# Early modulation in four column quarters, and the first four projection tiles summed quarter by quarter, in a one-core transformer layer

## The chip, the cores and the metric

The kernel runs on one core of a Trainium2 chip. The metric is the time of one execution on the device, in microseconds. The engines that matter here are TensorE (PE in the rows: matrix products and transposes), VectorE (DVE), ScalarE (ACT), GpSimd (POOL), SyncE (SP, which issues every DMA of this kernel), and the 16 DMA engines. Each engine works through its own list of instructions in the order in which the program wrote them, and waits on semaphores where it needs another engine's result.

## What is computed

One layer over 256 latent and 256 context tokens of width 1024, all in float32. Cut to what the change touches:

```
def modulate(x, gain, shift, scale):
    return rms_norm(x, gain) * (1 + scale) + shift

mod = jax.nn.silu(c) @ w_ada[i] + b_ada[i]
mod_c = jax.nn.silu(c_ctx) @ w_ada[i] + b_ada[i]
sh1, sc1, g1, sh2, sc2, g2 = jnp.split(mod[:, None, :], 6, axis=-1)

h = modulate(x, norm1[i], sh1, sc1)
hc = modulate(ctx, norm1[i], sh1c, sc1c)
qr, kr, vr, gr, qa, ka, va, gate_r, gate_a = split_in_proj(h @ w_in[i])
```

Behind it come retention over four heads, attention over eight, three output projections, a second modulation, and a mixture of 32 experts (384 MB of expert weights are read).

## The kernel before

**Projections.** A projection by a weight matrix is made in chunks of 512 output columns. A chunk's weights (1024 rows) arrive as two halves of 512 rows, 1 MB each ("half", 2n and 2n+1 for chunk n). ScalarE rounds a half to `wh` (`split_high`, L683), VectorE puts the rest into `wl` (`split_low`, L955), each one pass over 128x2048 numbers. The activations h are held the same way, as hH and hL, contracted dimension on the partitions, in 8 blocks k of 128. A tile is 128 tokens by 512 columns; each block k adds three products to it (`three`, L1491 to L1493), 24 for a whole tile.

**The start.** The rows of x are normed and transposed into xT (16 transposes, L1573). Shift and scale of the first modulation are columns 0 to 2047 of silu(c) @ w_ada. They are made in two passes h = 0, 1, each for 512 columns of the shift and 512 of the scale: four blocks ("scale", h, k) of 1 MB, in two DMAs of 512 KB with 2 KB packets (`load`, L573), each multiplied by four products of 512 columns (`scale_block`, L1565). ScalarE copies the sum out of PSUM (`mod1`, L738), four pairs of small products turn it into columns on the partitions (("cols", h), L1602), VectorE adds bias and gain in three short steps, and then hH (`high_rows`, L692) and hL (`low_rows`, L1039, L1033) of four blocks k are written. A first product waits for the first hL.

**The four open tiles.** `OPEN` lists the first four tiles: two of chunk 0 (qa) and two of chunk 1 (qr). After ("cols", 0) TensorE adds blocks 0 to 3 of each (`half_tile`, 12 products a tile), with three of the scale blocks of the second pass in between; then it transposes the context rows ("cT"), does the last scale block and ("cols", 1), and each tile's blocks 4 to 7. When the first of them is whole, ScalarE copies it (q_raw, L765), and a run of steps follows on both engines: squares, rotary steps (L1065, L1071), norm, the splits of the next chunk (L683 twice, L955 twice), the same for the second tile, the modulation of the context (L778, eight steps), and the rotary steps of the two qr tiles. The second tile of the vr chunk (vr 0, 3) reuses a bank that the last of these reads.

**What sets the order.** `psum_plan` lists all tiles in TensorE's order with the engine that reads each; ScalarE and VectorE walk the same list. `units` is the order in which SyncE issues the weight loads, `RING_START` and `RING` say into which of eight 8 KB places (raw0 to raw7) each goes. A load waits until its place's last user is done: a scale block's place is released by that block's products. SyncE issues strictly in order.

**The rest.** After the projections the experts' weights stream through nine places of 2 MB, 192 blocks, with 16 KB packets.

Of the kernel before, what the change touches and what calls it, by code (L numbers as in the profile page):

```python
# [4 lines left out]
P = 128  # L5
# [93 lines left out]
def psum_plan():  # L99
# [12 lines left out]
    plan += [(("cT", j), "act" if j % 2 else "dve") for j in range(4)] + [(("scale", 1), "act"), (("cols", 1), "dve")]  # L112
# [64 lines left out]
def bank_plan():  # L177

    first = {("xT", 0): 0, ("xT", 1): 1, ("xT", 2): 2, ("xT", 3): 3, ("scale", 0): 4, ("cols", 0): 5,
             ("cT", 0): 2, ("cT", 1): 3, ("cT", 2): 2, ("cT", 3): 3, ("scale", 1): 4, ("cols", 1): 5,  # L180
             OPEN[0]: 6, OPEN[1]: 7, OPEN[2]: 0, OPEN[3]: 1}
# [20 lines left out]
def hybrid_block(nc, x, ctx_in, norm2, w_ada, w_in, decay_f, decay_b, q_norm,  # L202
# [4 lines left out]
    with stack:  # L207
# [24 lines left out]
        mod1 = at("mod1", F + 32, [P, 2, CW])  # L232
# [325 lines left out]
        def _(sp):  # L558
            def load(n):
# [7 lines left out]
                elif unit[0] == "scale":  # L567
                    _, h, k = unit
                    dst = raw[s][:].rearrange("p (k c) n -> p k c n", c=2)
                    for kp in range(2):  # L570
                        src = w_ada[0, (2 * k + kp) * P:(2 * k + kp + 1) * P, 0:2 * D] \
                            .rearrange("p (c b n) -> p c b n", c=2, b=2)[:, :, h, :]
                        sp.dma_start(dst[:, kp], src).then_inc(raw_in[s], 16)  # L573
# [10 lines left out]
            for n in range(6):  # L584
                load(n)
            sp.dma_start(rows[:, 0:2, :], ctx_in[0].rearrange("(t p) d -> p t d", p=P)).then_inc(in_context, 16)
            for n in range(6, 11):
                load(n)
# [4 lines left out]
            load(11)  # L593
# [80 lines left out]
        def _(act):  # L674
# [13 lines left out]
            def high_rows(h):  # L688

                was_read(act, ("cols", h))  # L690
                for k in range(4 * h, 4 * h + 4):
# [22 lines left out]
            for n, (name, reader) in enumerate(PLAN):  # L714
# [20 lines left out]
                elif kind == "scale":  # L735
                    split_high(name[1])
                    full(act, name)
                    done(act.activation(mod1[:, name[1], :], bank_of(name)[:], ACT.Copy))  # L738
# [4 lines left out]
                elif name == ("cols", 0):  # L743
                    high_rows(0)
                    split_high(2)
# [5 lines left out]
                elif name == ("cols", 1):  # L751
                    high_rows(1)
                    split_high(3)
# [194 lines left out]
        def _(dve):  # L948
# [79 lines left out]
            def low_rows(h):  # L1028
# [7 lines left out]
                for k in range(4 * h, 4 * h + 4):  # L1036
# [4 lines left out]
                    if k % 4:  # L1041
                        rest(k - 1)
                rest(4 * h + 3)
# [40 lines left out]
            for n, (name, reader) in enumerate(PLAN):  # L1084
# [19 lines left out]
                elif kind == "cols":  # L1104

                    h = name[1]
                    ks = slice(4 * h, 4 * h + 4)
                    split_low(h)
                    full(dve, name)
                    m = bank_of(name)[:, 0:16].rearrange("p (k c s) -> p k c s", c=2, s=2)  # L1110

                    def both(i):
                        return cols_in[:, i, ks].unsqueeze(2).broadcast_to([P, 4, 2])
# [7 lines left out]
                    was_read(dve, ("xT", 3))  # L1121
                    if h == 0:
                        low_rows(0)
# [3 lines left out]
                    else:  # L1127
                        low_rows(1)
# [334 lines left out]
        def _(pe):  # L1463
# [83 lines left out]
            def half_tile(name, h):  # L1547
# [3 lines left out]
                halves(2 * n + h)  # L1551
                for k in range(4 * h, 4 * h + 4):
# [5 lines left out]
            def scale_block(h, k):  # L1558

                s = unit_landed(pe, ("scale", h, k))  # L1560
                w = raw[s][:].rearrange("p (k c) n -> p k c n", c=2)
                for kp in range(2):
# [406 lines left out]
```

## Time and profile before

| | us |
|---|---|
| median of three runs | 1462.74 |
| lowest, highest | 1461.19, 1462.89 |
| the profiled execution, its own time | 1460.53 |
| its span, first to last instruction | 1458.7 |

1.8 us of the profiled execution lie around its span, and it is 2.2 us below the median. In the span TensorE is busy for 1377.7 us, VectorE for 512.6, ScalarE for 326.3, GpSimd for 64.3. A row of the timeline gives start, length, engine, line, operation, the tile written and those read, the number of merged instructions, and in brackets how long the engine had been idle and for whom. TensorE's records overlap by their tails, so the spacing of starts is its pace. A float32 product has two records, a product of rounded numbers (L1491 to L1493) one.

### The profile page before, as it was taken

What the parts mean: (1) busy time and instruction counts of PE and PEld (TensorE: products, weight loads), DVE (VectorE), ACT (ScalarE), POOL (GpSimd) and SP (SyncE); (2) the same over time, 40 slices, a digit from 0 to 9 for tenths busy, and PEclk for the clock granted to TensorE, in tenths of its full rate; (3) what the DMA queues carried; (4) which work ended last, traced back from release to release, by engine and by line L of the source; (5) the groups of instructions that cost most, each with busy time, mean ns of one, the idle gap of its engine ahead of it and who ended that gap; (6) DMA issues with size and microseconds to landing.
All of it is one profiled execution on the core that took longest, in us unless ns stands there. A gap on an engine that the chain in (4) does not pass through costs nothing.

```text
span 1458.7 us, 16587 instructions
## 1 busy us (share of the span) xinstructions
PE 1377.7 (94%) x6322; PEld 727.8 (50%) x6322; DVE 512.6 (35%) x978; ACT 326.3 (22%) x535; POOL 64.3 (4%) x43
## 2 busy tenths in 40 slices
PE   5899999999999999999999999989899898999997
PEld 3588677878788863334343433333343342333332
DVE  3655545545577732222213112221221222112212
ACT  4644755424444321001010101001010010100000
POOL 0140033003000000000000000000000000000000
PEclk9999999999999999999999999999999999999999
DMA  9813311234678899999999999999999999999996
GB/s 359 310 58 115 116 58 67 108 140 162 215 272 298 348 383 378 390 428 429 428 428 428 428 430 428 429 427 429 430 428 429 428 428 430 428 429 429 426 427 285
DMA packets 67037, 491.75 MB, mean 337 GB/s; under 512 B 6000, under 2 KB 6640, under 8 KB 40080
## 3 DMA queue, kind: packets, MB, share of 16 engines
q1 hardware_dynamic: 66992, 491.14, 82.1%
q8 instruction: 29, 0.48, 0.1%
q14 instruction: 16, 0.13, 0.0%
HBM read 490.07 MB, written 1.05 MB: 337 GB/s over the span
## 4 chain that ended last, share of the span: by engine, by line
PE 67%; DMA 28%; DVE 2%; ACT 1%; issue 1%; SPq 1%; DVEq 0%; ACTq 0%
PE bank L1797 18%; DMA wx<-in_w_exp_in 16%; DMA wx<-in_w_exp_out 11%; PE bank L1815 9%; PE bank L1491 8%; PE bank L1493 8%; PE bank L1492 8%; PE bank L1774 3%; PE bank L1844 3%; PE bank L1668 2%; PE bank L1573 2%; PE bank L1826 2%; PE bank L1644 1%; PE bank L1656 1%; PE bank L1631 1%
## 5 line engine op out<-in xcount | busy, mean ns | idle before, releaser
L1797 PE MATMUL bank<-wx,xg 128*64 128x512 f32 x2048 | 464.4, 597 | 29.1 <-DMA wx<-in_w_exp_in 27.0
L1797 PEld LDWEIGHTS bank<-wx,xg 128*64 128x64 f32 x2048 | 141.2, 137 | 314.1 <-issue 289.8
L1815 PE MATMUL bank<-wx,act_t 128*64 128x512 f32 x992 | 230.4, 599 | 17.0 <-DMA wx<-in_w_exp_out 16.9
L1491 PE MATMUL bank<-wh,hH 128*128 128x512 f32 x416 | 173.0, 416 | 5.0 <-DVE hL L1033 4.1
L1493 PE MATMUL bank<-wh,hL 128*128 128x512 f32 x416 | 163.9, 394 | 0.0
L1492 PE MATMUL bank<-wl,hH 128*128 128x512 f32 x416 | 163.8, 394 | 0.0
L923 ACT ACTIVATE a_sb<-bank 128x512 f32<-128x512 f32 x32 | 19.1, 597 | 610.4 <-PE bank L1797 610.4
L1815 PEld LDWEIGHTS bank<-wx,act_t 128*64 128x64 f32 x992 | 68.0, 136 | 142.3 <-issue 139.0
L955 DVE TENSOR_TENSOR wl<-raw,wh 128x2048 fp32r<-128x2048 f32 x54 | 123.1, 2314 | 39.0 <-ACT wh L683 39.0
L1409 DVE COPY a_sb<-bank 128x512 f32<-128x512 f32 x32 | 22.1, 692 | 251.0 <-PE bank L1797 251.0
L683 ACT ACTIVATE wh<-raw 128x2048 fp32r<-128x2048 f32 x54 | 100.6, 1907 | 38.3 <-PE bank L1493 32.0
L1403 DVE COPY spreadT<-bank 128x256 f32<-128x256 f32 x32 | 13.6, 424 | 230.9 <-PE bank L1834 230.9
L1491 PEld LDWEIGHTS bank<-wh,hH 128*128 128x128 f32 x416 | 79.3, 191 | 25.6 <-issue 8.7
L1492 PEld LDWEIGHTS bank<-wl,hH 128*128 128x128 f32 x416 | 79.3, 191 | 19.5 <-issue 3.8
L1493 PEld LDWEIGHTS bank<-wh,hL 128*128 128x128 f32 x416 | 79.2, 190 | 17.1
L1343 DVE TENSOR_TENSOR gate<-bank,b_cols 128x256 f32<-128x256 f32 x64 | 24.2, 419 | 163.8 <-PE bank L1826 163.8
L1844 PE MATMUL bank<-out,spreadT 64*128 64x512 f32 x256 | 63.9, 616 | 0.9 <-DVE out L1372 0.9
L1774 PEld LDWEIGHTS bank<-onehot,u 128*128 128x128 f32 x320 | 51.6, 196 | 24.3 <-issue 21.9
L1774 PE MATMUL bank<-onehot,u 128*128 128x192 f32 x320 | 62.0, 337 | 0.0
L933 ACT ACTIVATE sig<-gate 128x512 f32<-128x512 f32 x32 | 20.2, 630 | 135.6 <-DVE gate L1350 135.6
L907 ACT ACTIVATE xg<-bank,shift 128x192 f32<-128x192 f32 x80 | 29.2, 417 | 86.6 <-PE bank L1774 86.6
L1826 PEld LDWEIGHTS bank<-ident,a_sb 128*128 128x128 f32 x256 | 33.3, 210 | 26.9 <-issue 25.2
(239 smaller groups left out, 1162.7 us busy)
## 6 DMA issues: line engine op xcount, KB each, us to landing
wx<-in_w_exp_in SPq DMA_DIRECT2D x128, 2048.0 KB, 37.1
wx<-in_w_exp_out SPq DMA_DIRECT2D x62, 2048.0 KB, 37.2
raw<-in_w_in SPq DMA_DIRECT2D x38, 1024.0 KB, 7.8
raw<-in_w_ada SPq DMA_DIRECT2D x16, 1024.0 KB, 5.0
raw<-in_w_ada SPq DMA_DIRECT2D x16, 512.0 KB, 12.0
raw<-in_w_ret_o SPq DMA_DIRECT2D x8, 1024.0 KB, 8.4
raw<-in_w_attn_o SPq DMA_DIRECT2D x4, 1024.0 KB, 8.9
raw<-in_w_out SPq DMA_DIRECT2D x4, 1024.0 KB, 7.7
```

The source lines that it names most:

```text
L683: act.activation(wh[n % 4][:], raw[s][:], ACT.Copy).then_inc(h_ready, 1)
L907: act.activation(xg[:, n, :, :].rearrange("p e c -> p (e c)"), banks[7][:, k * WIDTH:(k + 1) * WIDTH], ACT.Identity, bias=shift2[:, n:n + ...
L955: dve.tensor_tensor(wl[s][:], raw[s][:], wh[n % 4][:].bitcast(f32), ALU.subtract) \
L1491: pe.matmul(ps[:], hi, wh[wslot][:, kk, :], start=start, stop=False)
L1492: pe.matmul(ps[:], hi, wl[lslot][:, kk, :], start=False, stop=False)
L1493: return pe.matmul(ps[:], lo, wh[wslot][:, kk, :], start=False, stop=stop)
L1573: last = pe.transpose(ps[0:src.shape[1], j * src.shape[0]:(j + 1) * src.shape[0]], src, ident[0:src.shape[0], 0:src.shape[0]])
L1774: last = pe.matmul(banks[7][:, k * WIDTH:(k + 1) * WIDTH], u2[:, t, feature(KB // PARTS * part + k)], onehot[:, t, :, :].rearrange("p e c ...
L1797: last = pe.matmul(banks[4 + c][half * HALF:(half + 1) * HALF, :], xg[:, k, place_in_trio(u), :], wx[slot_of(m)][:, at_:at_ + CW], start=k ...
L1815: last = pe.matmul(banks[6][half * HALF:(half + 1) * HALF, :], acts[:, 4 * c + s, :], wx[slot_of(m)][:, s * D + half * CW:s * D + (half + ...
L1826: ins = pe.transpose(banks[4 + kk // 4][:, (kk % 4) * P:(kk % 4 + 1) * P], pairs[:, kk // 4, :, kk % 4], ident[:])
L1844: ins = pe.matmul(banks[2 * t + half][:], spreadT[rows_, t * P:(t + 1) * P], out2[rows_, :], start=False, stop=stop, skip_group_check=True)
```

## The change

The two passes of the early modulation become four, ("scale", q) and ("cols", q), each for 256 columns of the shift and 256 of the scale. A pass has two blocks of 1 MB, each loaded by four DMAs of 256 KB with 1 KB packets, and multiplied by eight products of 256 columns. A pass modulates two blocks k. After ("cols", q) for q = 0, 1, 2 TensorE adds blocks 2q and 2q+1 to all four open tiles (`quarter_tile`, six products a tile); the last quarter finishes them one by one. All products of a pass stand together, and none stands between the open tiles any more. The loads come as pass 0, half 0, half 2, context rows, pass 1, half 1, half 3, pass 2, small tables, pass 3. The splits of halves 0 and 2 now both stand behind the modulation of pass 0, those of halves 1 and 3 behind that of pass 1.

```diff
-    out = [("scale", 0, 0), ("scale", 0, 1), ("scale", 0, 2), ("half", 0), ("scale", 0, 3), ("half", 2)]
-    out += [("scale", 1, k) for k in range(3)] + [("half", 1), ("scale", 1, 3), ("half", 3)]
+    out = [("scale", 0, 0), ("scale", 0, 1), ("half", 0), ("half", 2), ("scale", 1, 0), ("scale", 1, 1)]
+    out += [("half", 1), ("half", 3)] + [("scale", q, k) for q in (2, 3) for k in range(2)]
...
-RING_START, RING = (0, 1, 2, 3, 4, 5, 6, 7, 0, 2, 1, 4), (6, 7, 0, 1, 3, 2, 5, 4)
+RING_START, RING = (0, 1, 2, 6, 4, 5, 3, 7, 0, 1, 4, 5), (0, 1, 4, 5, 2, 3, 6, 7)
...
-TRANSFERS = [2 if u[0] == "scale" else 1 for u in UNITS]
+TRANSFERS = [4 if u[0] == "scale" else 1 for u in UNITS]
...
-                _, h, k = unit
-                return (scale_used, 3 * h + k + 1) if k < 3 else (psum_full, TILE_AT[("scale", h)] + 1)
+                _, q, k = unit
+                return (psum_full, TILE_AT[("scale", q)] + 1) if k else (scale_used, q + 1)
...
+                    for kk in range(4):
+                        src = w_ada[0, (4 * k + kk) * P:(4 * k + kk + 1) * P, 0:2 * D] \
+                            .rearrange("p (c b n) -> p c b n", c=2, b=4)[:, :, q, :]
+                        sp.dma_start(dst[:, kk], src).then_inc(raw_in[s], 16)
...
                 elif kind == "scale":
-                    split_high(name[1])
                     full(act, name)
-                    done(act.activation(mod1[:, name[1], :], bank_of(name)[:], ACT.Copy))
+                    done(act.activation(mod1[:, name[1], :], bank_of(name)[:, 0:2 * P], ACT.Copy))
...
                 elif name == ("cols", 0):
                     high_rows(0)
+                    split_high(0)
                     split_high(2)
...
-                elif name == ("cols", 1):
-                    high_rows(1)
-                    split_high(3)
+                elif kind == "cols":
+                    high_rows(name[1])
+                    if name[1] == 1:
+                        split_high(1)
+                        split_high(3)
...
                     h = name[1]
-                    ks = slice(4 * h, 4 * h + 4)
-                    split_low(h)
+                    ks = slice(2 * h, 2 * h + 2)
                     full(dve, name)
...
+                    low_rows(h)
                     if h == 0:
-                        low_rows(0)
+                        split_low(0)
                         split_low(2)
                         dve.wait_ge(squares, 4)
                         norm_rows(4, 0)
-                    else:
-                        low_rows(1)
+                    elif h == 1:
+                        split_low(1)
                         split_low(3)
...
-                    if name[1] == 0:
-                        for n_, other in enumerate(OPEN):
-                            start_tile(other)
-                            half_tile(other, 0)
-                            if n_ == 2:
-                                start_tile(("scale", 1))
-                                scale_block(1, 0)
-                        scale_block(1, 1)
-                        scale_block(1, 2)
+                    if name[1] < 3:
+                        for other in OPEN:
+                            if name[1] == 0:
+                                start_tile(other)
+                            quarter_tile(other, name[1])
                 elif name in OPEN:
-                    tile(name, lambda ps: half_tile(name, 1))
+                    tile(name, lambda ps: quarter_tile(name, 3))
```

On ScalarE, before, behind the last copies of xT: raw_52 is half 0 in its place, raw_54 is half 2, mod_74 is `mod1`.

```order
L733 ACTIVATE xT<-bank 128x2x256 [waits psum_full] x2
L683 ACTIVATE wh_65<-raw_52 128x2048 [waits raw_in3]
L738 ACTIVATE mod_74<-bank 128x512 [waits psum_full]
L692 ACTIVATE hH<-xT,shift_170,scale_169 128x256 [waits psum_read_by_dve]
L692 ACTIVATE hH<-xT,shift_170,scale_169 128x256 x3
L683 ACTIVATE wh_67<-raw_54 128x2048 [waits raw_in5]
```

The same place on ScalarE in the changed kernel: raw_51 is half 0, raw_55 is half 2.

```order
L737 ACTIVATE xT<-bank 128x2x256 [waits psum_full] x2
L741 ACTIVATE mod_74<-bank 128x256 [waits psum_full]
L696 ACTIVATE hH<-xT,shift_170,scale_169 128x256 [waits psum_read_by_dve]
L696 ACTIVATE hH<-xT,shift_170,scale_169 128x256
L687 ACTIVATE wh_65<-raw_51 128x2048 [waits raw_in2]
L687 ACTIVATE wh_67<-raw_55 128x2048 [waits raw_in6]
```

The split of half 0 moved from ahead of the copy of the scale sum to behind the modulated rows.

On TensorE, before, at the second pass: behind the context transposes come the last scale block, the columns, and the first tile's blocks 4 to 7 (its last two products of a block stand left out here).

```order
L1573 MATMUL bank<-ident,rows 128x128 x3
L1565 MATMUL bank<-raw_50,silu_c 32x512 [waits raw_in1]
L1565 MATMUL bank<-raw_50,silu_c 32x512 x3
L1602 MATMUL bank<-sel,mod_74 128x4 [waits psum_read_by_dve,psum_read_by_act]
L1602 MATMUL bank<-sel,mod_74 128x4 x3
L1491 MATMUL bank<-wh_66,hH 128x512 [waits h_split,low_half_ready]
```

The changed kernel's TensorE at its second pass; the same group of rows stands there for passes 2 and 3 too, behind 24 products each.

```order
L1579 MATMUL bank<-ident,rows 128x128 x3
L1571 MATMUL bank<-raw_53,silu_c 32x256 [waits raw_in4,psum_read_by_act,silu_c_ready]
L1571 MATMUL bank<-raw_53,silu_c 32x256 x7
L1571 MATMUL bank<-raw_54,silu_c 32x256 [waits raw_in5]
L1571 MATMUL bank<-raw_54,silu_c 32x256 x7
L1606 MATMUL bank<-sel,mod_74 128x4 [waits psum_read_by_dve,psum_read_by_act]
L1606 MATMUL bank<-sel,mod_74 128x4
L1497 MATMUL bank<-wh_65,hH 128x512 [waits h_split,low_half_ready]
```

Where before one wait for a copy of the sum and for new rows of h stood between open products, there are now three.

## Rows read from the trace of the kernel before

**Rows 1.** The page: span, and the chain that ended last by engine.

```profile
span 1458.7 us, 16587 instructions
...
PE 67%; DMA 28%; DVE 2%; ACT 1%; issue 1%; SPq 1%; DVEq 0%; ACTq 0%
```

**Rows 2.** Stretch, length, busy us (count) by engine, granted clock, DMA share, GB/s.

```profile
75.00:200.00 125.00, 123.17 (x546) 96.93 (x545) 67.63 (x123) 67.97 (x124) 27.19 (x14) 1.00 0.24 85
...
420.00:520.00 100.00, 99.61 (x475) 81.72 (x473) 70.86 (x62) 41.83 (x43) 0.00 (x0) 0.98 0.84 319
...
600.00:1000.00 400.00, 387.88 (x1809) 147.66 (x1805) 94.07 (x253) 31.20 (x68) 0.00 (x0) 1.00 1.01 428
```

**Rows 3.** The same view, stretches of the first 75 us.

```profile
5.00:20.00 15.00, 6.97 (x40) 4.04 (x40) 4.11 (x10) 6.78 (x9) 0.00 (x0) 1.00 1.05 388
25.10:30.90 5.80, 5.80 (x14) 4.54 (x15) 4.52 (x10) 4.84 (x8) 0.00 (x0) 0.50 1.05 387
31.10:36.20 5.10, 5.10 (x23) 3.94 (x21) 1.42 (x2) 0.00 (x0) 0.00 (x0) 1.00 1.06 388
...
51.10:54.80 3.70, 3.70 (x9) 2.92 (x10) 2.78 (x6) 2.60 (x3) 0.00 (x0) 0.50 1.03 379
...
70.00:74.10 4.10, 1.31 (x8) 0.84 (x8) 3.93 (x8) 4.10 (x7) 4.10 (x6) 1.00 0.40 154
```

**Rows 4.** Timeline of TensorE, 12 to 26 us.

```profile
12.52 3.65 PE L1573 MATMUL bank<-ident,rows 128*128 128x128 f32 x16 [12.52 <-DVE rows L1049]
16.09 3.40 PE L1565 MATMUL bank<-raw,silu_c 128*32 128x512 f32 x24
20.30 1.06 PE L1565 MATMUL bank<-raw,silu_c 128*32 128x512 f32 x8 [0.81 <-DMA raw<-in_w_ada]
22.08 1.06 PE L1602 MATMUL bank<-sel,mod 128*128 128x4 f32 x8 [0.72 <-ACT mod L738]
25.05 0.77 PE L1491 MATMUL bank<-wh,hH 128*128 128x512 f32 x1 [1.91 <-DVE hL L1033]
```

**Rows 5.** Timeline of ScalarE and of VectorE, 16 to 26 us.

```profile
17.57 1.91 ACT L683 ACTIVATE wh<-raw 128x2048 fp32r<-128x2048 f32 x1 [0.77 <-DMA raw<-in_w_in]
21.43 0.60 ACT L738 ACTIVATE mod<-bank 128x512 f32<-128x512 f32 x1 [1.96 <-PE bank L1565]
23.78 2.08 ACT L692 ACTIVATE hH<-xT,shift,scale 128x256 fp32r<-128x256 f32 x4 [1.75 <-DVE shift L1118]
...
19.51 2.29 DVE L955 TENSOR_TENSOR wl<-raw,wh 128x2048 fp32r<-128x2048 f32 x1 [3.47 <-ACT wh L683]
```

**Rows 6.** Timeline of TensorE, 40 to 52 us.

```profile
40.16 1.92 PE L1565 MATMUL bank<-raw,silu_c 128*32 128x512 f32 x16
42.02 1.09 PE L1573 MATMUL bank<-ident,rows 128*128 128x128 f32 x8
...
44.48 1.07 PE L1565 MATMUL bank<-raw,silu_c 128*32 128x512 f32 x8
...
51.09 0.76 PE L1491 MATMUL bank<-wh,hH 128*128 128x512 f32 x1 [2.21 <-DVE hL L1033]
```

**Rows 7.** Timelines of ScalarE, of VectorE and of TensorE, 54 to 75 us.

```profile
55.91 0.60 ACT L765 ACTIVATE q_raw<-bank 128x512 f32<-128x512 f32 x1 [2.22 <-PE bank L1493]
...
59.11 3.70 ACT L683 ACTIVATE wh<-raw 128x2048 fp32r<-128x2048 f32 x2
...
61.04 4.49 DVE L955 TENSOR_TENSOR wl<-raw,wh 128x2048 fp32r<-128x2048 f32 x2 [0.31 <-ACT wh L683]
...
74.17 0.50 PE L1491 MATMUL bank<-wh,hH 128*128 128x512 f32 x1 [0.86 <-DVE roped L1071]
```

**Rows 8.** SyncE's issues, and DMA issues with count, KB, median us to landing.

```profile
2.62 3.12 SPq L573 DMA_DIRECT2D raw<-in_w_ada  x6
...
raw<-in_w_ada SPq DMA_DIRECT2D x16, 512.0 KB, 12.0
...
out<-x SPq DMA_DIRECT2D x2, 256.0 KB, 3.4
```

More of the change, by code:

```diff
@@ L111, in psum_plan @@
     plan = [(("xT", j), "act" if j % 2 else "dve") for j in range(4)] + [(("scale", 0), "act"), (("cols", 0), "dve")]
-    plan += [(("cT", j), "act" if j % 2 else "dve") for j in range(4)] + [(("scale", 1), "act"), (("cols", 1), "dve")]
+    plan += [(("cT", j), "act" if j % 2 else "dve") for j in range(4)]
+    for q in range(1, 4):
+        plan += [(("scale", q), "act"), (("cols", q), "dve")]
     reader = {"qr": "dve", "kr": "dve", "vr": "act", "gr": "dve", "qa": "act", "ka": "act",
@@ L583, in _ @@
             sp.dma_start(sel[:], consts[:, C_SEL:C_SEL + 8]).then_inc(in_ident, 16)
-            for n in range(6):
+            for n in range(4):
                 load(n)
             sp.dma_start(rows[:, 0:2, :], ctx_in[0].rearrange("(t p) d -> p t d", p=P)).then_inc(in_context, 16)
-            for n in range(6, 11):
+            for n in range(4, 10):
                 load(n)
@@ L592, in _ @@
             sp.dma_start(gains[:, 1, :], k_norm[0:1, :].broadcast_to([P, AD])).then_inc(in_rope_a, 16)
-            load(11)
+            for n in range(10, 12):
+                load(n)
             sp.dma_start(rope_r[:], consts[:, C_ROPER:C_ROPER + 1024]
@@ L690, in high_rows @@
                 was_read(act, ("cols", h))
-                for k in range(4 * h, 4 * h + 4):
+                for k in range(2 * h, 2 * h + 2):
                     act.activation(hH[:, k, CTX:], xT[:, k, CTX:], ACT.Identity, scale=scale1[:, k, 0:1],
@@ L1034, in rest @@
                         .then_inc(h_split, 1)
-                for k in range(4 * h, 4 * h + 4):
+                for k in range(2 * h, 2 * h + 2):
                     if k >= 2:
@@ L1545, in first_gather, with quarter_tile @@
                     last.then_inc(x_full, 1)
-            def half_tile(name, h):
+            def quarter_tile(name, q):
                 _, w, c_, t = name
                 n, cols = CHUNK_OF[(w, c_)], slice(t * P, (t + 1) * P)
-                halves(2 * n + h)
-                for k in range(4 * h, 4 * h + 4):
+                halves(2 * n + q // 2)
+                for k in range(2 * q, 2 * q + 2):
                     if name == OPEN[0]:
@@ L1556, in half_tile, with scale_block @@
                 return last
[L1558 to L1562, printed above, removed]
+            def scale_block(q, k):
+                s = unit_landed(pe, ("scale", q, k))
+                w = raw[s][:].rearrange("p a (c n) -> p a c n", c=2)
+                for kk in range(4):
                     for c in range(2):
-                        g_ = 2 * kp + c
-                        last = pe.matmul(bank_of(("scale", h))[32 * g_:32 * g_ + 32, :], silu_c[:, 2 * k + kp, :], w[:, kp, c, :],
-                                         start=k == 0, stop=k == 3)
-                if k < 3:
+                        g_ = 2 * (kk % 2) + c
+                        last = pe.matmul(bank_of(("scale", q))[32 * g_:32 * g_ + 32, 0:2 * P], silu_c[:, 4 * k + kk, :],
+                                         w[:, kk, c, :], start=k == 0 and kk < 2, stop=k == 1 and kk >= 2)
+                if k == 0:
                     last.then_inc(scale_used, 1)
@@ L1586, in _ @@
                                                     for k in range(2) for t in range(2)]))
-                elif name == ("scale", 0):
+                elif kind == "scale":
                     pe.wait_ge(silu_ready, 1)
-                    tile(name, lambda ps: [scale_block(0, k) for k in range(4)][-1])
-                elif name == ("scale", 1):
-                    tile(name, lambda ps: scale_block(1, 3))
+                    tile(name, lambda ps: [scale_block(name[1], k) for k in range(2)][-1])
                 elif kind == "ada":
@@ L1600, in emit @@
                     def emit(ps):
-                        for b in range(4):
+                        for b in range(2):
                             last = pe.matmul(ps[:, 4 * b:4 * b + 4], mod1[:, name[1], b * P:(b + 1) * P], sel[:, 0:4],
```

19 lines of the change are left out of this document (8 added, 11 removed).

## The prediction

> **What bounds the kernel now.** I read the chain of waits first: two thirds of the span are TensorE, a quarter DMA [rows 1]. The stretches say where: from 75 to 200 us TensorE is busy 123.2 of 125 us, from 420 to 520 us 99.6 of 100, and from 600 us the expert weights run at 428 GB/s with a DMA share of 1.01 [rows 2]. So TensorE's list sets when the projections end, which frees the places for the expert stream, which then runs at its own rate to the end. Whatever moves the start of TensorE's closed stretch at 74.17 us [rows 7] moves all behind it by as much. The question is what the change does to the first 74 us. There TensorE has three holes: to 25.05 us, waiting for the first hL [rows 4]; from 45.55 (44.48 + 1.07) to 51.09, the same wait for the second pass [rows 6]; and 70.0 to 74.1, where it is busy 1.31 of 4.10 us behind VectorE [rows 3]. After the first two its clock is granted at 0.50 (1.2 GHz) for a while, after the third it is not [rows 3].
>
> **What the loads allow.** Bytes are the same. In the start the DMA engines move 388 GB/s in 2 KB packets [rows 3], in the expert stream 428 in 16 KB packets [rows 2]. Per engine that is 84.5 ns and 612 ns a packet; on a straight line through both a 1 KB packet takes 47 ns, an estimated 349 GB/s, 0.6 us more for a pass of 2.1 MB. Before, the last block of pass 0 was waited for until 20.30 us, with 6.36 MB ahead and in it [rows 4]. In the changed kernel pass 0 is complete after 3.22 MB: 20.3 - 3.14/0.388 + 0.6 = 12.8 us. Going on so: half 0 at 15.5, half 2 at 18.2, context 20.9, pass 1 at 26.9, halves 1 and 3 at 29.6 and 32.3, pass 2 at 38.3, tables 39.4, pass 3 at 45.4. SyncE issues 16 more DMAs; at 0.52 us each (3.12/6) [rows 8] four of them cover 1 MB in 2.1 us, under the 2.9 us that it takes to move. Pass 3 waits for places that the products of pass 1 release, near 37 us below, which leaves its landing at about 46. Each load comes 3 us or more before its use below, so I cost the loads at nothing. Bounds: below nothing there is no gain, since no wait for a load is on the new path; above, 1 KB packets at half the rate of 2 KB ones land pass 0 at 17.6 us, 1.5 us behind TensorE's readiness at 16.1.
>
> One rule speaks against the change. The row shows sixteen DMAs of 512 KB in flight together at 388 GB/s, each 12.0 us from issue to landing [rows 3, 8]. The Trainium skill, page "DMA: Bandwidth & Descriptors", section "Bandwidth", says to batch a DMA to 1 MiB or more for three quarters of peak; by that page's fit of 2.0 us plus the bytes a 256 KB DMA would take 2.6 us, an estimate, and a pass of eight 21 us if they ran singly. This trace, where smaller DMAs than the page asks for overlap at near the same rate, does not bear that out.
>
> **The new path, step by step**, on the profiled execution's own scale.
> 1. The transposes end at 16.1 us as before [rows 4]. A pass's products are half as wide and twice as many per block: as much array work as two blocks now, which at full clock took 1.92 us [rows 6]. In the first pass they run partly in the stretch where three blocks took 3.40 [rows 4], so 2.3: end at 18.4.
> 2. Before, from the end of the sum (21.36) to the first product (25.05) went 3.69 us: copy 0.60, columns 1.06, short steps, first rows [rows 4, 5]. With half the width I take the copy at 0.38 (between 0.30, by columns alone, and 0.60) and the columns at 0.53: 2.9 us, bounds 2.6 and 3.7.
> 3. For pass 0 that is not the end. ScalarE now does two hH rows (2.08/2 = 1.04), and only then the split of half 0 (1.91), which before ran under the wait for loads at 17.57; VectorE's half follows (2.29) [rows 5]. Rows can start 1.67 us behind 18.4 (2.42 before, less 0.75): 20.1 + 1.0 + 1.9 + 2.3 = 25.4. The 4 us by which the modulation is earlier are lost to the split, and the first product moves by +0.3.
> 4. 24 products: 13 at 0.43 until 31 us (14 in 5.8 us), 11 at 0.23 (23 in 5.1) [rows 3]: 33.5. Context transposes 2.5 (42.02 to 44.48) [rows 6]: 36.0. VectorE and ScalarE have the context's norm ready near 30.
> 5. Three times: products of a pass 1.9, hole 2.9; between them 24 products 5.5 (24 x 0.23). 36.0 + 4.8 = 40.8; 46.3; 51.1; 56.6; 61.4. The splits of halves 1 and 3 (8.4 us on two engines that overlap by half) end near 47, before pass 2 needs VectorE.
> 6. Open tile 0 needs six more products, 1.4, and its copy starts at 62.9, where before it started at 55.91 [rows 7]: **+7.0 us**. Of it 4.1 are 18 products of the other open tiles that now stand ahead of it (78 against 60), the rest the holes (8.7 against 5.5), more scale products in that stretch (1.7), less the 1.8 of slow clock that stands in before's figure.
> 7. From that copy to 74.17 are 18.3 us, mostly VectorE and ScalarE: splits 3.70 and 4.49 (59.11, 61.04), rotary steps, context rows [rows 7]. The order of those steps is unchanged and they hang on tile 0, so the 18.3 stay. TensorE has fewer products to fill them with and just waits longer. Nothing is won back behind.
>
> **The clock.** Slow stretches cost before: 5.8 us with 14 products at 0.41 instead of 0.22, 2.7; and 3.7 us with 9, 1.7 [rows 3]. The hole in [rows 4] was 3.69 us with 1.06 of small work and was followed by 0.50; the one in [rows 3] was 4.1 with 1.31 and was not. The new ones, 2.9 with 0.53, lie by these. I take two of three as followed by a slow stretch, at the nearer price (products follow at once) of 1.7 to 1.8: **+3.6**. Bounds: none, 0; all three at 2.7, 8.1.
>
> Sum: 7.0 + 3.6 = +10.6. On the profiled execution 1460.53 + 10.6 = 1471.1; on the median, which is 2.2 above it, **1473.3 us**.
>
> **Rivals.**
> - No hole costs clock: the new holes are shorter than both that did. +7.0, and if the first slow stretch goes as well, 2.6 less: 1467.1 to 1469.7. For it: 4.1 us held in [rows 3].
> - All three do, or the small widths save nothing (holes 3.7, +2.4): +13 to +15.4, 1475.7 to 1478.1.
> - On the other side, TensorE's own sum decides: if the 18.3 us behind tile 0 shrink, since ScalarE and VectorE have their splits behind them by 47 us and need wait for nobody, the +7.0 vanish in them. Place: the copy of tile 0 to the second vr tile. TensorE's own work there is 42 products and three transposes, about 11 us; the rival holds if the other engines need under 11.3 instead of 18.3. Its price by TensorE's holes: 8.7 + 0.3 + 1.7 of scale products, less 5.5, 1.8 and the 2.8 at 70: +0.6, or -2.0 with the first slow stretch gone: 1460.7 to 1463.3. Against it: both engines are near full in that stretch, ScalarE 4.10 of 4.10, VectorE 3.93 [rows 3].
> - DMAs run singly. A lone DMA of 256 KB took 3.4 us (a store) [rows 8]; eight make 27 us a pass, four passes 109, the tiles end some 60 us later, 1520. The page's rule on small DMAs above is this case. Against it, 388 GB/s [rows 3].
>
> **How the numbers follow.** Forecast (one or two slow stretches, +8.5 to +12.6) 0.50; no clock cost 0.22; the dear case 0.14; TensorE's sum 0.07; DMAs singly 0.01; 0.06 for what I do not see, half of it a gain. The range from 1466.5 to 1479 takes in the first three. A measurement can tell 0.2%, 2.9 us: the third rival is mostly "same" (0.07), a gain by more 0.03, slower 0.90.
>
> **What would show it.** First product of tile 0 near 25.4 us behind VectorE's split, not a DMA; three holes of about 2.9 us that end on hL; q_raw's first copy near 63 to 67 us; the second vr tile 18.3 us behind it; loads never waited for. I am wrong if a block waits on its DMA, if the stretch behind tile 0 is shorter than 18.3, or if the holes are under 2.

## The result and the profile after

| | before | changed |
|---|---|---|
| median of five runs each, same chip, us | 1462.57 | 1478.45 |
| lowest, highest | 1460.39, 1462.89 | 1476.17, 1480.01 |
| profiled execution, its own time | 1460.53 | 1478.45 |
| span | 1458.7 | 1476.4 |

The ratio is 1.0112 (95% interval 1.0100 to 1.0123): 15.9 us slower between the medians, where 10.6 were forecast. Between the two profiled executions it is 17.9, as that of the kernel before lies 2.0 us under the median in this table and that of the changed kernel on it. The chain is nearly what it was [rows 1]; below is the page of the changed kernel.

```profile
span 1476.4 us, 16749 instructions
...
PE 67%; DMA 27%; DVE 3%; ACT 1%; issue 1%; SPq 0%; DVEq 0%; ACTq 0%
```

TensorE's timeline, 16 to 66 us, without the open tiles' products that waited for nothing; columns as in [rows 4].

```profile
16.30 2.27 PE L1571 MATMUL bank<-raw,silu_c 128*32 128x256 f32 x32
...
25.59 0.80 PE L1497 MATMUL bank<-wh,hH 128*128 128x512 f32 x1 [5.90 <-DVE wl L961]
33.55 1.03 PE L1579 MATMUL bank<-ident,rows 128*128 128x128 f32 x8
...
35.96 1.93 PE L1571 MATMUL bank<-raw,silu_c 128*32 128x256 f32 x32
...
41.55 0.76 PE L1497 MATMUL bank<-wh,hH 128*128 128x512 f32 x1 [2.55 <-DVE hL L1039]
48.51 1.93 PE L1571 MATMUL bank<-raw,silu_c 128*32 128x256 f32 x32
...
53.46 0.47 PE L1497 MATMUL bank<-wh,hH 128*128 128x512 f32 x1 [1.90 <-DVE hL L1039]
60.73 1.93 PE L1571 MATMUL bank<-raw,silu_c 128*32 128x256 f32 x32
...
65.68 0.76 PE L1497 MATMUL bank<-wh,hH 128*128 128x512 f32 x1 [1.90 <-DVE hL L1039]
```

Everything the change was to do is there: the first pass's products are done at 18.57 us (16.30 + 2.27), before at 21.36 [rows 4]. But the first product comes at 25.59 instead of 25.05, and it waited 5.90 us for VectorE's split of half 0, not for the modulation. Then come three holes instead of one. No row of TensorE in this stretch waits for a load.

ScalarE's timeline of the changed kernel, at the first pass and at the copy of open tile 0 (55.91 before, [rows 7]).

```profile
18.65 0.38 ACT L741 ACTIVATE mod<-bank 128x256 f32<-128x256 f32 x1 [1.64 <-PE bank L1571]
20.32 1.09 ACT L696 ACTIVATE hH<-xT,shift,scale 128x256 fp32r<-128x256 f32 x2 [1.29 <-DVE shift L1123]
21.32 3.69 ACT L687 ACTIVATE wh<-raw 128x2048 fp32r<-128x2048 f32 x2
...
68.61 0.60 ACT L771 ACTIVATE q_raw<-bank 128x512 f32<-128x512 f32 x1 [3.12 <-PE bank L1499]
```

VectorE's timeline behind the first, the second and the third pass; then GpSimd's at the second.

```profile
23.24 4.50 DVE L961 TENSOR_TENSOR wl<-raw,wh 128x2048 fp32r<-128x2048 f32 x2 [1.30 <-ACT wh L687]
...
39.63 1.18 DVE L1045 TENSOR_SCALAR modulated<-xT,scale,shift 128x256 f32<-128x256 f32 x2
40.73 1.54 DVE L1039 TENSOR_TENSOR hL<-modulated,hH 128x256 fp32r<-128x256 f32 x2
...
52.18 0.73 DVE L1045 TENSOR_SCALAR modulated<-xT,scale,shift 128x256 f32<-128x256 f32 x2
52.88 0.92 DVE L1039 TENSOR_TENSOR hL<-modulated,hH 128x256 fp32r<-128x256 f32 x2
```

```profile
39.48 0.72 POOL L1437 TENSOR_TENSOR turns<-rope_a,gains 128x256 f32<-128x256 f32 x1 [38.55 <-DMA gains<-in_attn_k_norm]
40.16 0.96 POOL L1443 TENSOR_TENSOR turns<-rope_a,gains 128x128 f32<-128x128 f32 x2
```

The same four steps of VectorE took 2.72 us beside GpSimd's and 1.65 without them; that is why the hole before 41.55 is 0.6 us longer than the other two, the first of the two hL steps being what it waits for.

Stretches of the changed kernel: start and end, length, busy us (count) of PE, PEld, DVE, ACT and POOL, granted clock, DMA share, GB/s.

```profile
5.00:20.00 15.00, 6.45 (x52) 4.80 (x52) 3.86 (x11) 5.25 (x9) 0.00 (x0) 1.00 1.06 375
24.20:31.00 6.80, 5.41 (x13) 4.30 (x14) 5.68 (x9) 3.09 (x6) 0.00 (x0) 0.52 1.07 377
41.20:44.60 3.40, 3.05 (x8) 2.46 (x9) 3.12 (x3) 3.13 (x2) 1.81 (x3) 0.54 1.01 325
54.90:58.20 3.30, 3.30 (x10) 2.61 (x9) 0.00 (x0) 0.00 (x0) 0.00 (x0) 0.53 0.53 199
65.10:71.90 6.80, 6.22 (x15) 4.96 (x16) 3.17 (x8) 2.41 (x12) 0.00 (x0) 0.52 0.57 217
85.60:92.30 6.70, 6.30 (x17) 4.75 (x17) 6.63 (x6) 3.63 (x5) 5.54 (x5) 0.51 0.00 0
```

After each of the three holes the clock was granted at about 0.50 for a while (1.2 of 2.4 GHz), and once more behind the wait that ends on the second vr tile, where the kernel before ran at full clock ([rows 7]: 0.50 us for its first product, below 0.80). TensorE's timeline there:

```profile
86.86 0.80 PE L1497 MATMUL bank<-wh,hH 128*128 128x512 f32 x1 [0.40 <-DVE roped L1077]
87.46 0.63 PE L1498 MATMUL bank<-wl,hH 128*128 128x512 f32 x1
```

**Where the 17.7 us between the spans of the two profiled executions are.** Tile 0's copy is 12.7 us later (68.61 against 55.91). The second vr tile is later by the same 12.7 (86.86 against 74.17), and its first twelve products took 5.3 us (86.86 to 92.15) instead of 2.9. That makes 15.1. The first product of attention's probabilities with va (L1644) starts at 175.9 against 160.7, 15.2 later. A further 1.2 us appear before the first expert product (549.8 against 533.4) and 1.3 within the expert stage.

### The profile page after: what moved, and what is told of

Read it like the earlier page. It is cut to its first block, busy times and chain, and to the rows that moved or that the text cites. A ratio compares the mean times of both kernels' runs of the same rounds, so it can differ in the third digit from the quotient of the medians.

```text
span 1476.4 us, 16749 instructions
## 1 busy us (share of the span) xinstructions
PE 1384.5 (94%) x6386; PEld 734.3 (50%) x6386; DVE 515.6 (35%) x984; ACT 326.9 (22%) x537; POOL 64.7 (4%) x43
## 4 chain that ended last, share of the span: by engine, by line
PE 67%; DMA 27%; DVE 3%; ACT 1%; issue 1%; SPq 0%; DVEq 0%; ACTq 0%
PE bank L1797 18%; DMA wx<-in_w_exp_in 16%; DMA wx<-in_w_exp_out 11%; PE bank L1815 9%; PE bank L1497 8%; PE bank L1499 8%; PE bank L1498 8%; PE bank L1774 3%; PE bank L1844 2%; PE bank L1668 2%; PE bank L1579 2%; PE bank L1826 1%; PE bank L1644 1%; PE bank L1656 1%; PE bank L1631 1%
```

## The experiments

Each kernel ran beside the kernel before on the same chip; three chips gave medians for the kernel before of 1462.4 (18 runs), 1462.21 (27) and 1462.02 (17). Ratios are to that. Each experiment has one trace, of one execution.

### The split of half 0 back ahead of the modulation

Done to the changed kernel, on ScalarE and in the same way on VectorE:

```diff
                 elif kind == "scale":
+                    if name[1] == 0:
+                        split_high(0)
                     full(act, name)
...
                 elif name == ("cols", 0):
                     high_rows(0)
-                    split_high(0)
                     split_high(2)
```

> The changed kernel with the split of half 0 put back ahead of the copy of pass 0's sum, on ScalarE and VectorE. Theory (path through the split): the split runs while pass 0's products run (half 0 should be in by 15.5 us), VectorE's half ends near 21.3 us, the first hL near 23, so the first open product comes near 23.1 instead of 25.6 us and everything behind moves by 2.5: about 1476 us, 1473 if the shorter first hole also keeps the clock at full. Rival (the first product is held by the rows or by a load, not by the split): first product still at 25 us or later, time that of the changed kernel, 1478.5.

Measured: 1472.22 us (1470.62 to 1472.66), ratio 1.0064 (1.0051 to 1.0077). TensorE's first open product, and ScalarE's copy of tile 0:

```profile
22.60 0.77 PE L1499 MATMUL bank<-wh,hH 128*128 128x512 f32 x1 [2.69 <-DVE hL L1040]
```

```profile
62.63 0.60 ACT L772 ACTIVATE q_raw<-bank 128x512 f32<-128x512 f32 x1 [1.98 <-PE bank L1501]
```

The first product is 3.0 us earlier and again waits for hL: step 3's reading, that the split eats the earlier modulation, is shown. The copy is 6.0 us earlier, more than the 3.0. Of the rest 0.6 us are the hole behind pass 1, which has the length of the other two here, as GpSimd's steps fall behind it. What is left is clock: the 24 products behind pass 2 ran at full clock (5.66 us against 7.27), and from the last pass's first product (60.83) to the copy it took 1.8 us here and 2.9 in the changed kernel. The holes of passes 2 and 3 were as long as there.

### Products of open tiles inside the holes

TensorE's order becomes: a tile's quarter, the sum of the next pass, another tile's quarter, the columns of that pass, two more quarters. `open_quarter` adds a quarter's six products to a tile, and starts the tile if the quarter is the first. As in the changed kernel, tile 0 is whole after 78 products.

```diff
+                    if name[1]:
+                        open_quarter(OPEN[2 if name[1] == 1 else 1], name[1] - 1)
...
-                    if name[1] < 3:
-                        for other in OPEN:
-                            if name[1] == 0:
-                                start_tile(other)
-                            quarter_tile(other, name[1])
+                    q = name[1]
+                    if q:
+                        for other in OPEN[3 if q == 1 else 2:]:
+                            open_quarter(other, q - 1)
+                    if q < 3:
+                        for other in OPEN[:1 if q else 2]:
+                            open_quarter(other, q)
```

> The changed kernel with TensorE's order alone altered: the products and the columns of pass q+1 stand between the open tiles of quarter q (tile, sum of q+1, tile, columns of q+1, two tiles), so that copy, columns and first rows run under open products. Theory (three holes of 3 to 3.7 us between the quarters, and the slow stretches behind them, are the main loss): the holes shrink to under 0.5 us each, tile 0's copy moves from 68.6 to near 56 us, total 1464 to 1467 us. Rival (the loads of the later passes bind once the holes are gone, pass 3 landing near 46 us): a wait on a DMA of the ada weights takes their place and the total stays above 1472. Rival (ScalarE or VectorE bind with their splits): the holes end on the split instead, above 1472.

Measured: 1466.82 us (1465.56 to 1473.04), 1.0038 (1.0024 to 1.0051). First products behind passes 1 and 2, the copy of tile 0, and the stretch between:

```profile
38.64 0.48 PE L1497 MATMUL bank<-wh,hH 128*128 128x512 f32 x1 [0.39 <-DVE hL L1039]
...
47.80 0.47 PE L1497 MATMUL bank<-wh,hH 128*128 128x512 f32 x1 [0.86 <-DVE hL L1039]
```

```profile
57.50 0.60 ACT L771 ACTIVATE q_raw<-bank 128x512 f32<-128x512 f32 x1 [2.54 <-PE bank L1499]
```

```profile
30.60:75.00 44.40, 37.12 (x245) 26.63 (x243) 28.22 (x53) 25.42 (x54) 10.04 (x11) 1.00 0.91 318
```

The same work with the holes filled by useful products: the waits for hL fall from 2.55 and 1.90 to 0.39 and 0.86, the third is gone, the clock stays at 1.00 for 44 us, and the copy is 11.1 us earlier. Of the loss of 15.9 us 11.5 are gone. So most of what the finer division cost lay in its holes and the clock behind them. Even without them it gains nothing: 4.4 us are still lost.

### Tile 0 alone ahead of the last pass

Quarter 2 is done for open tile 0 only; the other three take quarters 2 and 3 together.

```diff
-                        for other in OPEN:
+                        for other in OPEN[:1 if name[1] == 2 else 4]:
...
                 elif name in OPEN:
+                    if name != OPEN[0]:
+                        quarter_tile(name, 2)
                     tile(name, lambda ps: quarter_tile(name, 3))
```

> The changed kernel with quarter 2 added to tile 0 alone and the other three open tiles taking quarters 2 and 3 together, so that 60 instead of 78 products stand ahead of tile 0's end. Theory (what counts is when tile 0 is whole, as the 18.3 us behind it are VectorE's and ScalarE's): its copy comes 4.1 us or more earlier, near 62 to 64 us, the run to the second vr tile stays 18.3 us, total 1471 to 1474 us. Rival (TensorE's own sum decides): TensorE only moves work, total 1478 us.

Measured: median 1480.03 us (1472.24 to 1482.74), 1.0114 (1.0095 to 1.0134). The profiled execution took 1472.38. TensorE's last pass in it, and the copy of tile 0:

```profile
54.17 3.44 PE L1571 MATMUL bank<-raw,silu_c 128*32 128x256 f32 x32
...
60.63 0.71 PE L1497 MATMUL bank<-wh,hH 128*128 128x512 f32 x1 [1.90 <-DVE hL L1039]
```

```profile
63.51 0.60 ACT L771 ACTIVATE q_raw<-bank 128x512 f32<-128x512 f32 x1 [3.06 <-PE bank L1499]
```

The copy moved as expected (63.51), so the 18 products ahead of tile 0 do stand in the path of the traced execution. The expected median of 1471 to 1474 was missed; the rival's 1478 is nearer, and against the changed kernel (1.0112) nothing is gained. Two of six executions took 1472 us at a mean granted clock of 0.990 and 0.991, the other four 1479 to 1483 at 0.983 to 0.985. Where those four had their slower clock no trace shows, so that stays open. In the trace, of one of the two at 1472, the clock already fell behind the six products that now stand between the last two holes: the last pass took 3.44 us there, 1.93 in the changed kernel.

### The loads alone, in the kernel before

Each 512 KB DMA of the early weights becomes two of 256 KB with 1 KB packets, nothing else changes.

```diff
-                        sp.dma_start(dst[:, kp], src).then_inc(raw_in[s], 16)
+                        for n_ in range(2):
+                            sp.dma_start(dst[:, kp, :, 256 * n_:256 * n_ + 256], src[:, :, 256 * n_:256 * n_ + 256]) \
+                                .then_inc(raw_in[s], 16)
```

> The kernel before with nothing altered but its early modulation loads: each DMA of 512 KB in 2 KB packets becomes two of 256 KB in 1 KB packets. Its pass 0 waits for the last load at 20.3 us, so a slower stream shows at once. Theory (47 ns for a 1 KB packet): 4.2 MB take 1.2 us more, total 1463.8 us, DMA rate near 350 GB/s in the first 20 us. Rival (small DMAs or packets go at half rate): 8 us or more later, above 1470. Rival (no cost): 1462.6.

Measured: 1462.62 us (1461.36 to 1465.56), 1.0003 (0.9994 to 1.0012). The block that was waited for until 20.30 [rows 4]:

```profile
21.64 1.06 PE L1567 MATMUL bank<-raw,silu_c 128*32 128x512 f32 x8 [2.34 <-DMA raw<-in_w_ada]
```

This block came 1.3 us later, but the traced execution is the slowest of eleven (1465.56), and the median has not moved: the interval leaves at most 1.8 us. So the size of the DMAs explains little or none of the 15.9. It is not free either. The rate between 5 and 20 us:

```profile
5.00:20.00 15.00, 6.85 (x40) 4.04 (x40) 3.62 (x9) 6.26 (x9) 0.00 (x0) 1.00 1.07 357
```

That is 357 GB/s, near the prediction's estimate of 349 for 1 KB packets. The kernel before had 388 [rows 3], but the traces of its four variants below, all with 512 KB DMAs, had 372 to 380. The Trainium skill, page "DMA: Bandwidth & Descriptors", section "Bandwidth", asks for 1 MiB and more in a DMA. With many DMAs in flight this case shows a smaller price for ignoring that: 4 to 8% of the rate for halving 512 KB.

### Unused products in the holes of the changed kernel

Seven products of the identity with itself follow the columns of passes 1 to 3. Their result is not used; they only keep TensorE busy.

```diff
                     tile(name, emit)
+                    if name[1]:
+                        was_read(pe, ("cT", 2))
+                        for n_ in range(7):
+                            pe.matmul(banks[2][:, 0:P], ident[:], ident[:], start=True, stop=True)
```

> The changed kernel with seven products of the identity by itself (128 columns each, into a bank that is read no more, result unused) behind the columns of passes 1, 2 and 3, so that TensorE has work in the holes while it waits for the first hL. Nothing else moves. Theory (the holes cost their own length and, beside it, slow stretches behind them: 24 + 24 + 6 products partly at 0.43 instead of 0.23 us, about 4.4 us in the profile of the changed kernel): the holes stay as long, the stretches at 0.50 behind them go, total 1473 to 1475 us. Rival (the clock costs nothing that the rest does not absorb): 1478 us.

Measured: 1470.24 us (1469.28 to 1473.19), 1.0061 (1.0047 to 1.0076), 8.2 below the changed kernel, or 7.9 if each is taken against the kernel before beside it. The unused products and the first real ones behind them; the copy of tile 0; the clock:

```profile
38.18 1.81 PE L1613 MATMUL bank<-ident 128*128 128x128 f32 x14
40.22 0.47 PE L1497 MATMUL bank<-wh,hH 128*128 128x512 f32 x1 [0.23 <-DVE hL L1039]
...
50.80 0.47 PE L1497 MATMUL bank<-wh,hH 128*128 128x512 f32 x1 [0.23 <-DVE hL L1039]
...
61.37 0.47 PE L1497 MATMUL bank<-wh,hH 128*128 128x512 f32 x1 [0.24 <-DVE hL L1039]
```

```profile
63.03 0.60 ACT L771 ACTIVATE q_raw<-bank 128x512 f32<-128x512 f32 x1 [1.85 <-PE bank L1499]
```

```profile
30.00:80.00 50.00, 41.79 (x286) 31.66 (x285) 27.13 (x52) 24.91 (x53) 10.66 (x10) 1.00 0.84 285
```

This is the cleanest separation of the two terms. The dependencies are unchanged (each hole still ends on hL, 3.0 us behind its sum), and the clock behind them stays full: from one hole to the next the 24 products take 5.63 us (50.80 less 40.22, less the 4.95 of a pass and its hole), and the last six up to the copy 1.66. In the changed kernel they took 6.96, 7.27 and 2.93, so the slow clock cost 1.3, 1.6 and 1.3 us there, 4.2 in all. The copy is 5.6 us earlier. The other 1.3 come from elsewhere: pass 1 began 0.7 us earlier in this execution (35.27), and its hole is 0.6 shorter, GpSimd's steps having come later. At the second vr tile a slow stretch is left here too, 1.0 us cheaper. The rest of the gain, about 2 us between the two spans, lies behind it and was not traced to a place.

### Both repairs together

The edits of the first two experiments in one kernel.

> The changed kernel with both the early split of half 0 and the pipelined order of TensorE. Theory (the first hole, 2.5 us, and the three holes are independent terms): first open product near 23 us, tile 0's copy near 54 to 55 us, total 1462 to 1464 us, so about the kernel before. Rival (the context's norm or pass 3 bind once both are gone): the gain over the pipelined order alone is under 1 us, 1466 us.

Measured: 1466.44 us (1463.62 to 1470.65), 1.003 (1.002 to 1.0041), not distinguishable from the second experiment's 1466.82. TensorE's context transposes:

```profile
29.14 3.64 PE L1587 MATMUL bank<-ident,rows 128*128 128x128 f32 x16 [1.99 <-DVE rows L1056]
```

The first product again starts at 22.59, but the context rows, normed by VectorE behind its two splits, are now what TensorE waits for, and the copy of tile 0, at 57.37, is only 0.1 us earlier than in the second experiment. That is the rival's time. One cause removed uncovered the next wait.

### The kernel before with its second pass reordered

The first experiment's finding turned on the kernel before: TensorE does the last scale block ahead of the context transposes, and ScalarE copies the second sum ahead of the context copies. The split of half 1 goes ahead of them too, on ScalarE (where it belongs to the second sum) and on VectorE.

```diff
-    plan += [(("cT", j), "act" if j % 2 else "dve") for j in range(4)] + [(("scale", 1), "act"), (("cols", 1), "dve")]
+    plan += [(("scale", 1), "act")] + [(("cT", j), "act" if j % 2 else "dve") for j in range(4)] + [(("cols", 1), "dve")]
...
+                    if name == ("cT", 0):
+                        split_low(1)
                     full(dve, name)
...
-                    split_low(h)
+                    if h == 0:
+                        split_low(0)
```

> The kernel before, two passes as they were, with two moves: the last scale block of pass 1 stands ahead of the context transposes on TensorE, and the split of half 1 ahead of the context copies on ScalarE and VectorE. Theory (what the quarters were to shorten is the hole from 45.6 to 51.1 us, and that hole is mostly the split of half 1 ahead of copy and columns): the split runs near 39 to 42 us, copy and columns under the transposes, the first product of blocks 4 to 7 comes near 48.6 instead of 51.1 us, total 1459 to 1460.5 us. Rival (half 1 or the last scale block lands too late to be used earlier): the hole only moves, 1462.5 us.

Measured: 1458.97 us (1457.22 to 1461.31), 0.9975 (0.9965 to 0.9984), faster than both kernels. The second pass's first products in it:

```profile
48.52 0.76 PE L1494 MATMUL bank<-wh,hH 128*128 128x512 f32 x1 [1.92 <-DVE hL L1033]
49.08 0.63 PE L1495 MATMUL bank<-wl,hH 128*128 128x512 f32 x1
```

51.09 before [rows 6]; the copy of tile 0 is at 53.04, 2.9 us earlier, and the median is 3.2 us lower. The kernel before thus had room at this very place, in the order of three engines' work and without another pass.

### Unused products in the kernel before, and in the reordered one

Seven unused products behind both pairs of columns of the kernel before:

```diff
+                    if name[1] in (0, 1):
+                        was_read(pe, ("cT", 2) if name[1] else ("xT", 2))
+                        for n_ in range(7):
+                            pe.matmul(banks[2][:, 0:P], ident[:], ident[:], start=True, stop=True)
```

> The kernel before with seven products of the identity by itself (result unused) behind the columns of each of its two passes. Theory (slow stretches cost 2.7 and 1.7 us behind its two holes): the granted clock stays at full from 17 to 75 us, total 1458 to 1460 us. Rival (too little work to hold the clock behind the second hole, which is 5.5 us long with two idle pieces near 2 us): only the first goes, 1460 us. Rival (no effect of such work): 1462.5.

Measured: 1461.76 us (1460.26 to 1463.31), 0.9997 (0.9988 to 1.0006), no difference. TensorE at the second pass:

```profile
45.42 1.50 PE L1602 MATMUL bank<-sel,mod 128*128 128x4 f32 x8 [1.98 <-ACT mod L738]
46.78 3.33 PE L1609 MATMUL bank<-ident 128*128 128x128 f32 x14
```

The first hole is followed by full clock, and TensorE reaches the second wait 2.1 us earlier (45.42 against 47.52). That wait is as long as before (1.98 us). The clock falls behind it, while the columns run (0.68 between 45.40 and 46.70), before the unused products start, and these run at half speed themselves (3.33 us, above 1.81). They end so late that the first product starts at 49.77, though its hL was there at 48.99. Still the copy of tile 0 is 1.7 us earlier than before (54.16), and the second vr tile too (72.43). A slow stretch behind that tile, which the traced execution of the kernel before did not have, takes 1.6 us of it back. The same edit in the reordered kernel:

> The reordered kernel before (plan with the second columns' copy of the sum ahead of the context copies, split of half 1 ahead of them) with seven extra identity products behind each of its two pairs of columns; their result is not used. The reordered kernel measured 1458.97 us. Theory: the fill takes both slow stretches away that stand behind the two holes (5.8 us with 14 products and 3.4 us behind the second), and since the second hole is short there (1.9 us waited), the filler products lie inside it; tile 0's copy comes 2 to 3 us earlier than 53.04 and the time is 1455 to 1457. Rival: as in the filled kernel before, what the first stretch gains is waited for again at the second hole, which ends on VectorE's own list (split at 38.9, then the rows): copy within 1 us of 53.04, time 1458 to 1460.

> The same, with the seven unused identity products behind the first pair of columns only. Theory (both fills pay): between the two, the first stretch gone and the second kept, copy near 51.5 us, time 1457 to 1458. Rival (the second hole ends on VectorE's list): the second pass's first product stays within 0.5 us of 48.5, the time at 1458.5 to 1459.5; then any difference between this kernel and the one with both fills is the second fill's alone.

Measured: with both fills 1459.08 us (1456.96 to 1460.25), 0.9976 (0.9967 to 0.9985); with the first alone 1457.17 (1456.43 to 1459.22), 0.9972 (0.9961 to 0.9983), the lowest median of all. The two medians do not differ by more than their spread. Tile 0's copy came at 49.96 in both, at the early end of the first theory and earlier than the second had it, with the second pass's first product at 46.81 and 46.78. The rival's premise failed: in neither does that product wait on the split at 38.9 of VectorE's list. VectorE itself waits for TensorE's columns there, as it did in the reordered kernel. So of the two expectations each kernel met one half: with both fills the rival's time, with one the theory's time, and in neither the rival's mechanism. TensorE in the kernel with one fill at its second pass, and two stretches:

```profile
46.78 0.47 PE L1494 MATMUL bank<-wh,hH 128*128 128x512 f32 x1 [1.91 <-DVE hL L1033]
47.09 0.39 PE L1495 MATMUL bank<-wl,hH 128*128 128x512 f32 x1
```

```profile
23.00:69.00 46.00, 39.13 (x205) 28.32 (x205) 32.63 (x63) 30.45 (x60) 7.54 (x12) 1.00 0.99 362
69.50:72.50 3.00, 3.00 (x8) 2.35 (x9) 3.00 (x2) 2.13 (x4) 3.00 (x3) 0.50 0.00 0
```

Its VectorE around tile 0's copy:

```profile
49.43 2.29 DVE L955 TENSOR_TENSOR wl<-raw,wh 128x2048 fp32r<-128x2048 f32 x1 [0.88 <-ACT wh L683]
51.64 0.76 DVE L1065 TENSOR_TENSOR ropes<-q_raw,turns 128x256 f32<-128x256 f32 x2
```

The copy gained 3.1 us over the reordered kernel (53.04), the second vr tile 2.0 (71.30 to 69.26). The rotary steps start 1.7 us behind the copy, waiting for nothing but the split ahead of them on VectorE; in the reordered kernel they started 0.6 behind it. The slow stretch at 69.5 takes nothing back, as the reordered kernel has one of the same cost there, and the 2.0 agree with the 1.8 between the medians. The second fill brings nothing measurable: its hole is followed by full clock here even unfilled (0.39 us a product), while in the reordered kernel without fills a hole with the same wait (1.92 us) was followed by half clock. Whether a hole costs clock is not in its length alone. In the kernel with both fills the first one ran at half clock (3.25 us), and the first open product came 1.0 us later (26.27 against 25.24):

```profile
26.27 0.75 PE L1494 MATMUL bank<-wh,hH 128*128 128x512 f32 x1
```

## Why the prediction was right, and where it was off

The direction, the bound and the range held; the median is 5.2 us above the forecast and 0.6 under the top of the range. It is 0.4 us above the dearest time of the second rival (1478.1), to which the prediction gave 0.14, and the terms came out otherwise than that rival had them too. By its steps:

| step | forecast | measured |
|---|---|---|
| 1: first pass's products end | 18.4 | 18.57 |
| 3: first product, behind VectorE's split | 25.4 | 25.59 |
| 4: context transposes done | 36.0 | 35.96 |
| 2, 5: scale products and hole, three times | 4.8 each | 5.59, 4.95, 4.95 |
| 5: 24 products between holes | 5.5 | 6.96, 7.27 |
| 6: tile 0's copy, clock left out | 62.9 | 64.4 (68.61 less 4.2 of slow clock) |
| 7: copy to second vr tile | 18.3 | 18.25 |
| loads | never waited for | never waited for |

- **Steps 1, 3 and 4** are right to 0.2 us, and the first experiment shows step 3's cause by undoing it.
- **Steps 2 and 5, the hole.** Two were 3.0, in place of 2.9. The first was 3.66: mis-sized by GpSimd's steps at 39.5 us, which the prediction did not look at. It is within the bound of 3.7 given for one hole, but the sum took 2.9. The three holes with their scale products are 1.1 us over.
- **Step 6, +7.0**, is short by 1.5. With the slow clock taken out the copy moved by 8.5: beside the 1.1 of the holes, two lots of 24 products at full clock take 5.63 us each and not 5.5, and the last six up to the copy 1.66 and not 1.4. The filled kernel's +7.1 (63.03) meets the forecast only because its pass 1 began 0.7 us earlier and its first hole was 0.6 shorter. The parts that the step names add up to 7.2, not 7.0. That 18 products stand ahead of tile 0 is borne out by the third experiment's copy at 63.51.
- **Step 7** is right. The third rival needed this stretch to shrink from 18.3 to 11; it measured 18.25 in the changed kernel, 18.27 with filled holes, 18.26 with the holes pipelined.
- **The clock up to the copy, +3.6**, was near the 4.2 measured, by two errors that offset each other: it took two of three new holes, where all three were followed by a slow stretch, and 1.7 to 1.8 us for one, where they cost 1.3, 1.6 and 1.3.
- **The clock behind the copy is the step that failed.** 2.4 us came at the second vr tile, a place that the forecast put at nothing, since [rows 3] showed full clock behind the wait there. All the clock together is 6.7, under the upper bound of 8.1. How much of the 2.4 belongs to the change is open. In the traces of the kernel before with small loads, with unused products and reordered, a slow stretch of seven or eight products follows at the same tile, so the full clock there in the one trace of the kernel before may be the exception; of the changed kernel's variants the one with both repairs had full clock there too.

Up to the end of that stretch this makes 15.1 in place of 10.6: 1.5 by step 6, 0.6 by the clock up to the copy, 2.4 by the clock behind it.

The rest of the difference between the two spans, 1.2 us before the experts and 1.3 among them, was not settled. It lies between executions whose times differ by as much: over the runs of one kernel the time follows the mean granted clock (the pipelined kernel: 1465.6 to 1466.8 at 0.993 and 0.994, 1473.0 at 0.988).

Not tried: the new places and order of loads alone, without the four passes; the fourth experiment bounds only the size of the DMAs.

## What to carry to other kernels

A reduction cut into more passes gives its first result earlier, but each pass costs one round trip over the other engines, unless the order of work puts products of an earlier pass into it (here that gave back 11.5 of 15.9 us, and still the kernel with fewer passes was faster). And look at what the engine behind the early result does next: here the early 2.8 us went into a split that had stood under the old wait. Behind holes of 3.0 to 3.7 us the slow clock cost another 1.3 to 1.6 here; count it for every hole, and again at the next wait downstream. Unused products in a hole helped where they ran at full clock; where it had fallen they took twice as long and held up the real ones (0.6 us in the filled kernel before).

## What the runs showed of the hardware

- **Short holes cost clock, but not every one of them.** Waits of 1.9 to 2.6 us, with 0.6 us of small products inside the hole, were each followed by a stretch at 1.2 GHz in the changed kernel; in the kernel with one fill a wait of 1.91 us was followed by 2.4 GHz. In the first experiment all three waits were 1.90 us, and the 24 products behind the second ran at 2.4 GHz throughout. One piece of code can go both ways: the seven unused products behind the first columns took 1.81 us in the kernel with one fill and 3.25 in the one with two, where they are the same instructions.
- **VectorE and GpSimd slow each other.** Two modulated steps and two hL steps took 2.72 us beside GpSimd's table steps, 1.65 otherwise. In the first experiment GpSimd's two steps L1445 took 2.92 us beside VectorE's splits and 0.87 behind them. The Trainium skill, page "SBUF — State Buffer", section "SBUF: two separate sides", has the two engines share a pair of ports that one instruction holds for its whole length, for VectorE among other cases when it has two inputs in SBUF; the rows agree in kind, splits and hL steps being of that form.
